# Two orders of matmul groups made uniform, and a small load moved to the seam between two networks

**Profiler page.** How to read it: one execution, slowest core, us unless ns; L and a number is a source line. 1 busy time by engine, 2 the same in 40 slices (tenths; PEclk the granted TensorE clock), 3 DMA queues, 4 the chain that set the end, 5 groups by cost and what they waited for, 6 DMA issues and landing times.

```text
span 2122.1 us, 34616 instructions
## 1 busy us (share of the span) xinstructions
PE 1946.7 (92%) x13305; PEld 1523.2 (72%) x13305; DVE 922.5 (43%) x1865; ACT 737.7 (35%) x1161; POOL 699.9 (33%) x552
## 2 busy tenths in 40 slices
PE   7989999999999999999999987859999999889866
PEld 7879899988889899887868753324578687644424
DVE  6552446615543456516765441112357644522212
ACT  6555343345545443323323122212233232222212
POOL 6557647885768567820002000000000030000000
PEclk9999999999999999999999989979999999999988
DMA  8235345553444345544310469998333203698693
GB/s 257 96 104 180 118 144 194 179 198 101 132 136 170 119 160 182 195 134 143 143 60 2 171 276 418 421 420 315 139 109 124 96 1 139 279 389 355 277 421 151
DMA packets 173188, 405.81 MB, mean 191 GB/s; under 512 B 18483, under 2 KB 113094, under 8 KB 148214
## 3 DMA queue, kind: packets, MB, share of 16 engines
q1 hardware_dynamic: 169302, 390.20, 49.6%
q0 software_dynamic: 3744, 13.63, 1.7%
HBM read 400.53 MB, written 3.28 MB: 190 GB/s over the span
## 4 chain that ended last, share of the span: by engine, by line
PE 75%; DMA 6%; DVE 6%; SPq 4%; ACT 3%; DVEq 2%; issue 2%; ACTq 1%; POOL 0%; POOLq 0%
PE ps L1033 11%; PE ps L1034 10%; PE ps L1035 10%; PE ps L1358 9%; PE ps L1750 7%; SPq L945 4%; PE ps L1772 3%; DMA weight_ring<-in_w 2%; PE ps L1531 2%; DVEq L2289 2%; DMA last_pair<-in_w 1%; PE ps L1194 1%; DMA spare<-in_w 1%; PE ps L1120 1%; PE ps L1783 1%
## 5 line engine op out<-in xcount | busy, mean ns | idle before, releaser
L2246 POOL TENSOR_TENSOR weight_ring<-weight_ring 128x512 fp32r<-128x512 f32 x460 | 630.8, 1405 | 283.9 <-ACT weight_ring L1847 266.4
L1033 PE MATMUL ps<-weight_ring 128*128 128x256 f32 (+1 forms) x1648 | 495.8, 301 | 8.8 <-DVE acts L2363 6.0
L1034 PE MATMUL ps<-acts,weight_ring 128*128 128x256 f32 x1216 | 342.9, 282 | 0.0
L1035 PE MATMUL ps<-weight_ring 128*128 128x256 f32 x1216 | 340.5, 280 | 0.0
L1033 PEld LDWEIGHTS ps<-weight_ring 128*128 128x128 f32 x1648 | 311.1, 189 | 28.4 <-issue 19.0
L1847 ACT ACTIVATE weight_ring<-weight_ring 128x2048 fp32r<-128x2048 f32 x126 | 238.5, 1910 | 136.7 <-PE ps L1035 129.3
L1034 PEld LDWEIGHTS ps<-acts,weight_ring 128*128 128x128 f32 x1216 | 229.8, 189 | 2.0 <-issue 1.7
L1035 PEld LDWEIGHTS ps<-weight_ring 128*128 128x128 f32 x1216 | 231.0, 190 | 0.0
L1358 PE MATMUL ps<-acts,weight_ring 128*128 128x272 f32 x896 | 211.0, 394 | 1.4 <-ACTq L2193 1.4
L2268 POOL CAST row_of<-slot_token 128x1 uint32 (+1 forms) x26 | 4.8, 184 | 605.4 <-DVE slot_token L2939 605.4
L1358 PEld LDWEIGHTS ps<-acts,weight_ring 128*128 128x128 f32 x896 | 169.3, 190 | 38.7 <-issue 2.4
(11 more groups left out here) (485 smaller groups left out, 3540.1 us busy)
## 6 DMA issues: line engine op xcount, KB each, us to landing
weight_ring<-in_w SPq DMA_DIRECT2D x112, 1024.0 KB, 22.2
weight_ring<-in_w_gate_up SPq DMA_DIRECT2D x44, 1024.0 KB, 5.0
weight_ring<-in_w_in SPq DMA_DIRECT2D x16, 2048.0 KB, 9.0
acts<-in_w SPq DMA_DIRECT2D x32, 1024.0 KB, 24.6
weight_ring<-in_w_down SPq DMA_DIRECT2D x22, 1024.0 KB, 4.9
weight_ring<-in_x_wkv SPq DMA_DIRECT2D x16, 1024.0 KB, 5.2
spare<-in_w SPq DMA_DIRECT2D x16, 1024.0 KB
h_area<-in_w SPq DMA_DIRECT2D x16, 1024.0 KB
```

Source lines behind the costliest of these rows:

```text
L1033: nc.tensor.matmul(o, wh, xh, start=start, stop=False)
L1034: nc.tensor.matmul(o, wh, xr, start=False, stop=False)
L1035: return nc.tensor.matmul(o, wr, xh, start=False, stop=stop)
L2246: nc.gpsimd.tensor_tensor(r12(w), w, r12(high[:, n % HIGH, part]).bitcast(F32), ALU.subtract).then_inc(rest_ready, 1)
```

**Old kernel.**

- median of three executions: 2124.02 us (2123.82 to 2135.52)
- the profiled execution: 2124.02 us, its span 2122.1 us
- PE busy: 1946.7 us (92%)
- DVE / ACT / POOL busy: 922.5 / 737.7 / 699.9 us
- PE in the chain that ended last: 75%, DMA 6%, DVE 6%
- mixer of layer 0, mixer of layer 1, seam: about 30 to 150 us, 490 to 600 us, 929 to 943 us
- PE, stretch 925 to 942 us: 17.00 of 17.00 us busy, granted clock 1.00, DMA 203 GB/s

**Task.**

```python
def first_block(x, mem, ...):
    for i in range(DEPTH):                      # 2
        u = rms_norm(h, mix_pre_g[i])
        y = dilated_attention_mixer(...) if i == 0 else differential_attention_mixer(...)
        h = h + rms_norm(y, mix_post_g[i])
        y = memory_cross_attention(...)         # then a SwiGLU FFN
        ...
# in both mixers: q, k get a partial rotary embedding, then softmax(q k^T) v per head
def second_block(x, meta_tokens, ...):
    h = jnp.concatenate([meta, x], axis=1)      # 16 + 256 tokens
    for l in range(DEPTH):
        proj = h @ w_in[l]                      # delta net + sparse attention, then a mixture of experts
        ...
```

**Modification.** Three things. The meta rows get another place, inside `z_gate` (a tile of the second network, whose memory the first network uses too), and their load moves from near the program's start to the seam: SP issues it once the last tile of the first network is complete, behind the loads of the first two weight chunks of the second network. In PE's order of the mixers, S[0], S[1] of the first group stand ahead of q0 as in all other groups. And in the mixer of layer 0, V[2], V[3] come ahead of rot_k on PE, and H[3] ahead of rot_k on DVE.

```diff
--- before.py
+++ after.py
@@ -322,7 +322,7 @@
         def expert_count(l, g, m):
 
             return 32 * (l * len(range(expert_slot(g, m), 96, XS)) + (12 * g + m) // XS + 1)
-        meta_rows = spare[0:META, 0:DM]
+        meta_rows = z_gate[:, :, :].rearrange("p h t -> p (h t)")[0:META, 0:DM]
 
         def T2(name):
             return tab2[:, O2[name][0]:O2[name][0] + O2[name][1]]
@@ -558,11 +558,10 @@
                 names, (S, T, V, N, H, Q) = parts(kind, g)
                 q0, q1, k0, k1, v0, v1 = [(*name, j) for name in names for j in range(2)]
                 rot_q, rot_k = ([("rot", g)], [("rot", 4 + g)]) if g < 4 else ([], [])
-                before = [q0, S[0], S[1], q1] if g == 1 else [S[0], S[1], q0, q1]
                 if kind == "A":
-                    order += [*before, *({1: [("memT",)], 2: [("mem",)]}.get(g, [])), T[0], T[1], S[2], S[3], k0, V[0], V[1], *rot_q, k1, T[2], T[3], v0, *rot_k, V[2], V[3], v1]
+                    order += [S[0], S[1], q0, q1, *({1: [("memT",)], 2: [("mem",)]}.get(g, [])), T[0], T[1], S[2], S[3], k0, V[0], V[1], *rot_q, k1, T[2], T[3], v0, V[2], V[3], *rot_k, v1]
                 elif g < 4:
-                    order += [*before, T[0], k0, T[1], V[0], *rot_q, k1, V[1], v0, *rot_k, v1]
+                    order += [S[0], S[1], q0, q1, T[0], k0, T[1], V[0], *rot_q, k1, V[1], v0, *rot_k, v1]
                 else:
                     order += [S[0], S[1], q0, q1, T[0], k0, T[1], V[0], k1, V[1], v0, ("ss",), v1]
             return order + ([("mk", 3, 0), ("sub",), ("mk", 3, 1)] if kind == "B" else [("mk", 3, 0), ("mk", 3, 1)])
@@ -595,7 +594,7 @@
                 memory = [("memory", c) for c in range(4)] if g == 4 else []
                 order += [S[0], *memory[:2], S[1], *memory[2:], N[0], N[1]]
                 if kind == "A":
-                    order += [S[2], S[3], N[2], N[3], H[1], *rot_q, *rot_k, H[3]]
+                    order += [S[2], S[3], N[2], N[3], H[1], *rot_q, H[3], *rot_k]
                     if g == 2:
                         order += [("mem",)]
                 else:
@@ -909,7 +908,6 @@
                 if n == 2:
                     sp.dma_start(memin, A["mem"][0].rearrange("(t p) n -> p t n", p=P)).then_inc(mem_in, 16)
                 if n == 3:
-                    sp.dma_start(meta_rows, A["meta_tokens_2"]).then_inc(meta_in, 16)
                     for l in range(DEPTH):
                         sp.dma_start(grows[0:48, 1 + l, :],
                                      A["conv_w_2"][l].rearrange("w (t p) -> (w t) p", p=P)).then_inc(mem_in, 16)
@@ -927,6 +925,7 @@
                 if slot == "second":
                     b, u = tiles[("d", 1, 3)]
                     sp.wait_ge(full[b], u)
+                    sp.dma_start(meta_rows, A["meta_tokens_2"]).then_inc(meta_in, 16)
                     narrow_weights(0)
                     sp.dma_start(tab2[:, EARLY:W2], A["tables2"][:, EARLY:W2]).then_inc(const2_in[0], 16)
                     for l in range(DEPTH):
```

**Outcome.** The kernel now needs 0.54% more time.

The changed kernel takes 2146.73 us (median of 11 executions, 2138.16 to 2150.94) where the kernel before takes 2135.52 us (11 executions, 2123.82 to 2138.4): a ratio of 1.0054, 95% interval 1.0036 to 1.0074, so about 11.5 us or half a per cent slower. Executions of one and the same kernel spread over some 15 us, in part by where the clock falls in the second network, so small parts are measured in the traces, up to the first projection of the second network. The two profiled executions took 2124.02 and 2136.57 us, with spans of 2122.1 and 2134.7 us; both lie at the low end of their kernel's times, and the 2124.02 us that the forecast started from was the median of only three executions, 11.5 us under the median of the eleven. The first projection began at 942.52 before and begins at 954.69 now, 12.2 us of the 12.6; from there to the end both take 1180 us.

The account below looks back on a forecast made before the run. The prediction took PE, 92% busy, to bound the kernel. Its terms +3.0, +2.4, +0.7 and -1.5 summed to +4.6 us on 2124.0, or 2128.6; it forecast 2128.5 us, range 2123 to 2134.

Parts of the forecast that it names:

- The seam: Between the two networks: the meta rows land near 938.7 us behind the 2 MB chunk, 3.0 us later than wanted; +3.0 us.
- the 6.31 us follow that wait: At the seam: PE's 14 matmuls without use, 6.31 us long, come after its wait for the meta rows.
- The first S of layer 0's mixer: Layer 0, first group: S loses q0's 2.8 us as cover, but PE waited about 2 us for T anyhow; +0.7 us.
- The rotation of k behind V and H: Layer 0's mixer: H[3], V[2], V[3] delay S by about 1.1 us in two groups, 0.2 in the third; +2.4 us.
- Layer 1's mixer: With S ahead of q0, S starts 1.5 us sooner and q0 fills PE's wait ahead of T; -1.5 us.
- The strongest way to the other side: Meta load shares DMA engines, landing before 935.8; DVE takes H[3] without delaying S; only the 1.5 us gain remains: 2122.5 us.

**Why the prediction was wrong.**

The forecast was 2128.5 us, 4.6 us slower, with a range up to 2134; measured were 2146.73 us and 11 to 12 us slower. The direction was right, the size was less than half. Two things failed, and they add up. One is the price of the change, below. The other is where the forecast started: 2124.02 us was the median of three executions of the kernel before, and eleven have a median of 2135.52 us. That alone is 11.5 of the 18.2 us between forecast and result, and with the right price of 12 us the sum would still have come out near 2136 us, beyond the range's end. With the base of eleven executions and the forecast's 4.6 us it would have been 2140, beyond the range too. The kernel's executions spread over some 15 us, and the forecast gave the base no width.

The main cause of the slowdown: the change makes TensorE wait longer at two places, 3.9 us each, with the granted clock lower behind both, and delays the scores' product S in three head groups of layer 0 by waits of 1.1 to 1.4 us. In the profiled executions the second network's first projection starts 12.2 us later: 5.6 us come from the seam, 3.6 from the first S of layer 0's mixer, 3.6 from the later rotation of k, 0.6 from a fall of the clock at the end of that mixer, and 1.2 are given back in layer 1's. Filling just one wait (ahead of layer 0's first S) with 8 matmuls without use cut that part from 3.3 to 0.8 us and held the clock at 1.00, where it had been 0.50.

- The seam, forecast +3.0, measured +5.6 in the changed kernel and +6.4 with the late load alone. That the load queues behind the 2 MB chunk, and that the 14 matmuls without use follow its wait, was right: issued ahead of the chunk, the load landed after 2.0 us in place of 8.6, and the seam took 12.04 us as before. The wait was 3.9 us and not 3.0: the load landed later than was read from the window in which the chunk still moved. The step that failed is "the 6.31 us follow that wait": they became 8.00 us at the lower clock.
- The first S of layer 0's mixer, moved ahead of the projection q0: forecast +0.7, measured +3.3 with this alone. That the old waits for T, the transposes of the probabilities, would take back part of q0's 2.8 us was right, in kind and in size: with the wait filled the delay was 0.8 us. The other 2.5 us are the clock, 0.50 between 43 and 49 us. This term was mis-sized most, and it had no clock in it.
- The rotation of k behind V and H (the product with the values and the copy of its output) in layer 0, forecast +2.4, measured +3.6 at the last group's S with this alone. Two groups came as forecast, 1.2 and 0.9 us against 1.1. In the group where 0.2 was forecast, from a slack of 0.96 us ahead of S, it was 1.4. DVE began the rotation of k 1.29 us later, beyond the 1.19 us lost by then, and its multiplication of k took 1.78 us in place of 0.68; less the slack of 0.96 us that is the 1.4.
- A fall of the clock behind the last group's S, 0.6 us, stood in no term. It isn't shown to come from the change: with the order of the first network untouched and only the meta rows' load moved, the clock fell there in two of three traces, for 0.4 and 0.5 us.
- Layer 1's mixer, forecast -1.5, measured -1.2. S began 1.6 us sooner against the work ahead of it, and the 2.58 us wait for T is gone.
- "The strongest way to the other side" did not come about: the load waited its turn in place of sharing the DMA engines, and S was late in each of the three groups that DVE should have served in time.

The sum took each wait at its length. The rows it used had the clock at 1.00, and it carried that over to a kernel with longer waits. The forecast needed one more question: does TensorE's idle time stay as short as in those rows? It went from 1.13 to 3.89 us at layer 0's first S, and from none to 3.86 us at the seam. Of the 12.2 us, about 2.5 + 1.7 + 0.6 = 4.8 us are the lower clock, as measured by the filled wait, the 14 matmuls, and the shift from S to T. The terms' error is 7.6 us; the rest, 2.8 us, is the longer wait at the seam (0.9), the rotation of k (1.2), layer 1 (0.3) and 0.4 at the first S, of which 0.3 is a difference between two traces.

What stays open: how much of the delay the whole times carry for each part. The medians bear out the whole change and, just about, the late load (+6.5 us by the medians, interval -0.4 to +9.2), but not the two parts in layer 0 by themselves: 2129.39 us with S ahead of q0 alone and 2131.49 us with the rotation of k alone, against 2136.04 us before. Their sizes are readings of one trace each. Open too is which of DVE's lengths hang on POOL. The same multiplication of k took 0.68, 1.49 and 1.78 us at different places, and nothing was run to part the causes. The Trainium skill, "GPSIMD Engine Reference", Specifications, says that GpSimd shares SBUF interfaces with VectorE's instructions that have two SBUF inputs; the long ones here did run while POOL was busy, but so did the one of 0.68 us at 98.76 in the kernel before.

**What to carry to other kernels.**

Price a new wait of TensorE by its length and by the granted clock behind it: a wait of 3.9 us cost 5.6 us and more at the seam, and 2.5 us on top at layer 0's first S. Put work without use, where a kernel has it, ahead of the wait that it can hide, and a small load that is needed first ahead of the large one in the queue: either of the two took nearly all of the seam's cost away. Before a consumer is moved ahead of independent work, look at what that work was covering. And take the base of a forecast from more than a few executions, or give it its spread.

**What the runs showed that was not expected.**

- At one place of the program, around a wait of 1.98 us that all these kernels have, the clock stayed at 1.00 in two traces and fell in six, for 0.4 to 1.2 us; in two of the six the order of work up to there was that of the kernel before.
- A 64 KB load took 2.0 us ahead of a 2 MB one, and 8.6 us when it was issued 0.4 us behind it.
- The second network, the same instructions in all kernels, took 1180 us from its first projection to the end in the profiles of the kernel before and of the changed one, 1182 us in three others, and 1189 to 1192 us in the last three, as 947.0 to 2138.8 with the rotation of k moved alone. In the window of 1550 to 1600 us the clock was 1.00 in the first two and 0.93 in that last. This goes with much of the spread of whole times, and is why parts of 2 to 5 us were read from the traces.
